# Moving convolution taps, a table load, a key unit and the pool scale in a two-layer decoder trunk

## The diff under test

In the two b units and the k units VectorE's taps are dealt out anew (layer 1: 2 taps ahead of the product with the sigmoid and 10 in place of 5 behind it; layer 2: 1 tap ahead of it). ScalarE's first instruction uses Sigmoid in place of Square, and in layer 2 a small Sigmoid stands behind the copy of the first key unit, ahead of unit b. Of the 48 products of that key unit, 39 keep their place and 9 (`range(5, KC)` of the second half) go behind the projection a; its copy moves with them, and VectorE's `mix_lo` goes ahead of the split of a later weight unit. The pool scale is applied to the gates by eight ScalarE copies in each layer, and VectorE's two products per bank with scale and gate become one product of 128 x 512.

```diff
-            a.activation(unused[:, 0:1], ones[:, 0:1], ACT.Square)
+            a.activation(unused[:, 0:1], ones[:, 0:1], ACT.Sigmoid)
...
+                    if j < 4:                                  # ScalarE, unit gate
+                        act.wait_ge(gate_ready, 8 * L + j + 1)
+                        for c in (2 * j, 2 * j + 1):
+                            a.activation(gates[:, c, :], gates[:, c, :], ACT.Copy,
+                                         scale=col(PS0, L, KC, c)).then_inc(gate_scaled, 1)
...
-                if kind == "k":
-                    act.wait_ge(*full(("k", L, j)))
-                    a.activation(kT[:, 2 * j:2 * j + 2, :], ...)
-                    if (L, j) == (1, 0):
-                        for b in range(4):
-                            mix_hi(1, b)
+                if (kind, L, j) == ("a", 1, 0):
+                    k_copy(1, 0)
+                    a.activation(unused[:, 1:2], ones[:, 0:1], ACT.Sigmoid)
+                if (kind, L, j) == ("k", 1, 0):
+                    for b in range(4):
+                        mix_hi(1, b)
+                elif kind == "k":
+                    k_copy(L, j)
...
+                if (kind, L, j) == ("k", 1, 0):                # VectorE, now ahead of lo(n + 2)
+                    for b in range(4):
+                        mix_lo(1, b)
                 if n < NA - 1 and (kind, j) not in (...):
                     lo(n + 2)
...
                 if kind == "b":
+                    if j:
+                        conv_taps(L, 2 - L)
                     dve.wait_ge(sig_b, 2 * L + j + 1)
...
-                    conv_taps(L, 5)
+                    conv_taps(L, 10 if (L, j) == (0, 1) else 5)
...
                 if kind == "wpool":
+                    dve.wait_ge(gate_scaled, KC * L + KC)
                     for b in range(4):
+                        gp = gates[:, 2 * b:2 * b + 2, :]
                         dve.wait_ge(*full(("wpool", L, b)))
-                        for c in range(2):
-                            k = 2 * b + c
-                            v.scalar_tensor_tensor(gates[:, k, :], bk(("wpool", L, b))[:, c * S:c * S + S],
-                                                   col(PS0, L, KC, k), gates[:, k, :], ALU.mult,
-                                                   ALU.mult).then_inc(zp_ready, 1)
+                        v.tensor_tensor(gp, bk(("wpool", L, b))[:, :].rearrange("p (c s) -> p c s", c=2), gp,
+                                        ALU.mult).then_inc(zp_ready, 2)
...
+            def k_part(n, c, chunks):                          # TensorE
+                ps = claim(("k", 1, 0)) if (c, chunks[0]) == (0, 0) else bk(("k", 1, 0))
+                cs = slice(c * P, c * P + P)
+                for k in chunks:
+                    ins = mm3(ps[:, c * S:c * S + S], wh[:, k, cs], wl[:, k, cs], mTh[:, k, :], mTl[:, k, :],
+                              k == 0, k == KC - 1)
+                if (c, chunks[-1]) == (1, KC - 1):
+                    done(ins, ("k", 1, 0))
...
                     first_unit(n, L)
                     if L == 0:
                         other_vectors()
+                    else:
+                        k_part(n - 1, 1, range(5, KC))
...
+                elif (kind, L, j) == ("k", 1, 0):
+                    pe.wait_ge(mT_lo, 16)
+                    k_part(n, 0, range(KC))
+                    k_part(n, 1, range(5))
+                    mix_T(1, lambda t: (xn_ready, 2 * XN["mix", 1] + t + 1))
```

More of the change, by code:

```diff
@@ L398, in trunk @@
             "conv_silu", "s_hi", "s_lo"))
-        pool_tail = sem("pool_tail")
+        pool_tail, gate_scaled = sem("pool_tail"), sem("gate_scaled")
         zc_ready, z_ready, z_hi, z_lo, x_add, kT_ready, v_ready, qT_ready = (sem(n) for n in (
@@ L925, in v_copies, with k_copy @@
                                  ACT.Copy).then_inc(v_ready, 1)
+            def k_copy(L, j):
+                act.wait_ge(*full(("k", L, j)))
+                a.activation(kT[:, 2 * j:2 * j + 2, :], bk(("k", L, j))[:, :].rearrange("p (c s) -> p c s", c=2),
+                             ACT.Copy).then_inc(kT_ready, 1)
             def copy_hi(out, in_, full_label, s):
@@ L983, in _ @@
                                      scale=gcol("mem", ML, c)).then_inc(mT_hi, 1)
-                if kind == "k":
-                    act.wait_ge(*full(("k", L, j)))
-                    a.activation(kT[:, 2 * j:2 * j + 2, :],
-                                 bk(("k", L, j))[:, :].rearrange("p (c s) -> p c s", c=2),
-                                 ACT.Copy).then_inc(kT_ready, 1)
-                    if (L, j) == (1, 0):
-                        for b in range(4):
-                            mix_hi(1, b)
+                if (kind, L, j) == ("a", 1, 0):
[6 more added lines that the diff above has]
+                    k_copy(L, j)
                 if (kind, j) == ("v", 0):
@@ L1349, in _ @@
                 if kind == "wpool":
+                    dve.wait_ge(gate_scaled, KC * L + KC)
                     for b in range(4):
+                        gp = gates[:, 2 * b:2 * b + 2, :]
                         dve.wait_ge(*full(("wpool", L, b)))
-                        for c in range(2):
-                            k = 2 * b + c
-                            v.scalar_tensor_tensor(gates[:, k, :], bk(("wpool", L, b))[:, c * S:c * S + S],
-                                                   col(PS0, L, KC, k), gates[:, k, :], ALU.mult,
-                                                   ALU.mult).then_inc(zp_ready, 1)
[L1358 to L1361, removed]
+                        v.tensor_tensor(gp, bk(("wpool", L, b))[:, :].rearrange("p (c s) -> p c s", c=2), gp,
+                                        ALU.mult).then_inc(zp_ready, 2)
+                if kind == "k" and (L, j) != (1, 0):
                     conv_taps(L, TAPS * CC if j == 3 else 8 + L)
@@ L1809, in feature_major @@
                         done(ins, lab)
+            def k_part(n, c, chunks):
+                wh, wl = split(n)
+                wh = wh.rearrange("p (k n) -> p k n", k=KC)
+                wl = wl.rearrange("p (k n) -> p k n", k=KC)
+                ps = claim(("k", 1, 0)) if (c, chunks[0]) == (0, 0) else bk(("k", 1, 0))
[5 more added lines that the diff above has]
+                    done(ins, ("k", 1, 0))
             def first_unit(n, L):
@@ L1915, in _ @@
                     feature_major(n, lambda i: (kind, L, j), mTh, mTl, KC, 256)
-                    if (L, j) == (1, 0):
-                        mix_T(1, lambda t: (xn_ready, 2 * XN["mix", 1] + t + 1))
                 elif kind == "cout":
```

## The computation

```python
h = rmsnorm(x, g_mix[i])
u_pool, v_conv, gate_logits = jnp.split(h @ w_in[i], split_at, axis=-1)
gate_pool, gate_conv = jnp.split(jax.nn.sigmoid(gate_logits), 2, axis=-1)
y_pool = causal_multiscale_pool(u_pool, w_pool[i], pool_scale[i])   # (pooled @ w_pool) * pool_scale
# conformer_conv: u = a * sigmoid(b); causal depthwise conv of 31 taps; layernorm; silu; @ w_conv_out
y_conv = conformer_conv(v_conv, w_dw[i], b_dw[i], conv_ln_g[i], conv_ln_b[i], w_conv_out[i])
x = x + (gate_pool * y_pool + gate_conv * y_conv) @ w_mix_out[i]
h = rmsnorm(x, g_xattn[i])
m = rmsnorm(mem, g_mem[i])
x = x + memory_cross_attention(h, m, w_xq[i], w_xkv[i], w_xo[i])
```

## Baseline

| what | value |
|---|---|
| median time | 1432.11 us |
| time of the profiled execution | 1431.22 us |
| its span | 1429.5 us |
| TensorE (PE) busy | 1413.3 us, 99% of the span |
| VectorE (DVE) busy | 1148.8 us, 80% |
| ScalarE (ACT) busy | 906.8 us, 63% |
| PE, DVE, ACT busy from 42 to 115 us (layer 1: a to k) | 73.00, 71.18, 32.60 of 73 us |
| PE, DVE, ACT busy from 115 to 153 us (layer 1: k to cout) | 36.50, 34.52, 21.77 of 38 us |
| PE, DVE, ACT busy from 425 to 517 us (layer 2: start to k) | 91.98, 80.11, 42.34 of 92 us |
| PE, DVE, ACT busy from 517 to 556 us (layer 2: k to cout) | 37.03, 37.55, 20.80 of 39 us |

### One profiled run, no edit

One profiled execution on the slowest core, in us unless ns is written; L12 is line 12 of the kernel. 1 busy time (PEld: TensorE's weight loads), 2 busy tenths in 40 slices (PEclk: granted clock), 3 DMA queues, 4 the chain that ended last, 5 costly groups with the idle time before them and its releaser, 6 DMA issues.

```text
span 1429.5 us, 20228 instructions
## 1 busy us (share of the span) xinstructions
PE 1413.3 (99%) x7573; PEld 1220.4 (85%) x7573; DVE 1148.8 (80%) x1052; ACT 906.8 (63%) x813; POOL 64.2 (4%) x97
## 2 busy tenths in 40 slices
PE   9999999999999999999999999999999999999997
PEld 8998898888889998988888888888888888888885
DVE  7999855554557999656888988888888888898997
ACT  6446455534445445555777777777777777777775
POOL 1004000000000002002300000000000000000200
PEclk9999999999999999999999999999999999999999
DMA  9566944555655554538999999999999999999990
GB/s 311 172 202 204 340 179 152 189 188 180 201 179 177 178 167 156 194 133 329 396 399 388 392 378 378 396 360 404 389 368 392 368 391 395 360 393 386 379 390 31
DMA packets 189226, 413.18 MB, mean 289 GB/s; under 512 B 8846, under 2 KB 94190, under 8 KB 189166
## 3 DMA queue, kind: packets, MB, share of 16 engines
q1 hardware_dynamic: 184366, 398.41, 77.1%
q0 software_dynamic: 3328, 12.58, 2.3%
q10 hardware_dynamic: 1472, 1.34, 0.3%
HBM read 397.10 MB, written 15.20 MB: 288 GB/s over the span
## 4 chain that ended last, share of the span: by engine, by line
PE 86%; issue 6%; DVE 4%; ACT 2%; DMA 1%; POOL 1%; DVEq 0%; POOLq 0%; SPq 0%; ACTq 0%
PE bank L1718 27%; PE bank L1720 27%; PE bank L1719 27%; PE bank L2137 1%; DVE WL L1213 1%; PE bank L2028 1%; PE bank L2047 1%; DVE arena L1277 1%; ACT WH L883 1%; DMA xrows<-ysb 0%; PE bank L2144 0%; DMA xs<-in_x 0%; PE bank L1762 0%; DVE arena L1355 0%; DVE WL L1608 0%
## 5 line engine op out<-in xcount | busy, mean ns | idle before, releaser
L1608 DVE TENSOR_TENSOR WL<-arena,WH 128x2048 fp32r<-128x2048 f32 x261 | 594.6, 2292 | 78.6 <-ACT WH L1138 77.4
L1138 ACT ACTIVATE WH<-arena 128x2048 fp32r<-128x2048 f32 x261 | 500.8, 1919 | 127.0 <-PE bank L1720 127.0
L1718 PE MATMUL bank<-WH,XH 128*128 128x512 f32 x1008 | 396.7, 394 | 0.3 <-DVE WL L1608 0.3
L1720 PE MATMUL bank<-WH,XL 128*128 128x512 f32 x1008 | 392.9, 390 | 0.0
L1719 PE MATMUL bank<-WL,XH 128*128 128x512 f32 x1008 | 392.3, 389 | 0.0
L1213 DVE TENSOR_TENSOR WL<-arena,WH 128x2048 fp32r<-128x2048 f32 (+1 forms) x108 | 246.1, 2280 | 97.8 <-ACT WH L883 97.8
L883 ACT ACTIVATE WH<-arena 128x2048 fp32r<-128x2048 f32 (+1 forms) x109 | 206.1, 1894 | 70.2 <-PE bank L1720 63.0
L1720 PEld LDWEIGHTS bank<-WH,XL 128*128 128x128 f32 x1008 | 189.2, 188 | 40.0
L1718 PEld LDWEIGHTS bank<-WH,XH 128*128 128x128 f32 x1008 | 189.3, 188 | 39.1 <-issue 1.3
L1719 PEld LDWEIGHTS bank<-WL,XH 128*128 128x128 f32 x1008 | 189.4, 188 | 38.1
L1718 PE MATMUL bank<-XH,WH 128*128 128x256 f32 x592 | 168.2, 284 | 1.7 <-ACT arena L924 1.3
(11 more groups left out here) (273 smaller groups left out, 1338.5 us busy)
## 6 DMA issues: line engine op xcount, KB each, us to landing
arena<-in_w_moe_gu SPq DMA_DIRECT2D x128, 1024.0 KB, 6.8
arena<-in_w_moe_down SPq DMA_DIRECT2D x88, 1024.0 KB, 8.4
arena<-in_w_moe_gu SPq DMA_DIRECT2D x96, 512.0 KB, 6.5
arena<-in_w_in SPq DMA_DIRECT2D x27, 1024.0 KB, 5.1
arena<-in_w_ffn_gu SPq DMA_DIRECT2D x44, 512.0 KB, 4.8
arena<-in_w_xkv SPq DMA_DIRECT2D x16, 1024.0 KB, 5.3
arena<-in_w_ffn_down SPq DMA_DIRECT2D x11, 1024.0 KB, 4.9
arena<-in_w_mix_out SPq DMA_DIRECT2D x8, 1024.0 KB, 5.3
```

Source lines behind the costliest of these rows:

```text
L1138: a.activation(WH[:, (NA + i) % HL, :], raw[s], ACT.Copy).then_inc(hi_ready, 1)
L1608: v.tensor_tensor(WL[:, (NA + i) % HL, :], raw[(i % NM) % RING_M], WH[:, (NA + i) % HL, :].bitcast(F32), ALU.subtract).then_inc(lo_ready, 1)
L1718: te.matmul(out, ah, bh, start=start, stop=False, skip_group_check=shared)
L1720: return te.matmul(out, al, bh, start=False, stop=stop, skip_group_check=shared)
```

## Measured

Run time stayed within half a per cent, down by 0.17%.

The changed kernel takes 1429.61 us (median of 21 executions, 1428.14 to 1431.83), the kernel before 1432.14 us in the same series (21 executions, 1431.20 to 1433.92). The ratio is 0.9983 with a 95% interval of 0.9977 to 0.9989: faster by 0.17%, 2.5 us.

What follows compares the result with a forecast made beforehand. TensorE, busy 99% of the span, was taken to set the end, so only its own waits can be won. Channel sums 0.5 + 0.4, pool scale 0.6 and hidden gaps 0.3 gave 1.8 us, so 1430.3 us, range 1428.6 to 1432.0.

Steps and rivals of the forecast that it cites:

- a change of less than 0.2%: Whole kernel: within 0.2% had chance 0.75, faster by over 0.2% 0.20, slower by over 0.2% 0.05.
- TensorE's own waits for the sum and for the pool product's bank: TensorE's winnable waits: 1.8 us in two for the channel sum, 0.7 us in two for the pool product's bank.
- The seven taps taken from the last key unit of layer 1: Layer 1 channel sum: 2.79 us of taps move into VectorE's earlier idle time, so TensorE's whole 0.5 us wait goes.
- The one tap of layer 2: Layer 2 channel sum: one moved tap is worth 0.4 us of the 1.3 us wait, and 0.9 stays.
- The pool scale: Pool products: three take 2.07 us against six in 2.36, removing about 0.3 us in each layer, 0.6 in all.
- 0.3 us of hidden gaps: Layer 2's start: no wait is seen; the split key unit wins 0.3 us of gaps hidden between matmuls.
- The table load of 1.28 us: ScalarE's way to the sigmoid: the load comes off it, but TensorE waits for no sigmoid, so 0.
- The value copies: Copies of the value product: TensorE's two waits, 1.3 us, stay because the change leaves their chain alone.
- Slower, if ScalarE's scalings push VectorE back: Layer 1 gate units: weight halves 1.2 us later per gate, TensorE waits 3 us more, 1435 us; slower by over 0.2%: 0.05.
- A gain ahead of the router counts in full at the end: Unstated step: the 1.8 us of gains in layers 1 and 2 was taken in full off the end time.

## Looking back

### Why the prediction was right, and where a step of it missed

The main cause: TensorE, busy 99% of the time, waited in few places for VectorE's conv and pool work, and the change shortened just these waits. The taps dealt out earlier took 1.44 us off TensorE's way to the router, and the pool scale on ScalarE another 1.44 us, each measured with that part alone; together with the rest the whole change took 2.83 us off, once the earlier landing of x in that execution (0.35 us) is left out. The measured gain is 2.5 us of 1432.1, 0.17%. The forecast was a gain of 1.8 us, to 1430.3 us in a range of 1428.6 to 1432.0, most likely a change of less than 0.2%; 1429.61 us lies inside it. That its sum came this near is in part luck: the taps and the pool scale were put 1.4 us too low together, and 0.3 us were counted for the key unit, which won nothing.

- *TensorE's own waits for the sum and for the pool product's bank are what can be won: right.* With the key unit and the table loads alone TensorE's starts up to the router moved by at most 0.1 us, apart from the landing of x.
- *The seven taps taken from the last key unit of layer 1 remove a wait of 0.5 us there: the mechanism right, the term mis-sized.* With the taps alone it measured 1.04 us. The wait itself was 0.64 us, and the variance product behind it had a wait of its own that the profile does not draw (a step of 0.42 us between starts where 0.23 is usual). GpSimd's pooling starts behind the last tap and slows VectorE's additions of two tensors (0.7 us alone, 1.23 us beside it); with the taps earlier it is done before the variance needs them. The products restarting behind the two waits cost the rest, 0.2 us.
- *The one tap of layer 2 is worth 0.4 us: right.* With the taps alone it measured 0.41 us, and the wait for the sum that is left is 0.9 us as forecast.
- *The pool scale removes 0.3 us in each layer: the mechanism right, and of the gains the term that missed most.* With the pool scale alone it measured 0.73 and 0.74 us. The forecast set six old products of VectorE, 2.36 us, against three new ones at 0.69 us each, 2.07 us. But 0.69 us is how long one is drawn; they start 0.60 us apart (four took 2.48 us), so three took 1.88 us where six old ones took 2.44 us, and the bank came free 0.56 us sooner. TensorE's drawn idle time at the bank, 0.33 us, seemed to bear the small figure out. Products of 256 columns start 0.12 us apart and are drawn 0.28 us long, so 0.15 us of that pause were covered, and the restart took 0.07 us more. The first mix product, 0.16 us late behind the same slower pool products, was not counted at all.
- *0.3 us of hidden gaps go at the start of layer 2 with the split key unit: wrong.* With the key unit, its copy and the table loads alone nothing was won, -0.12 to -0.09 us from one key unit to the next, and the kernel took 1431.88 us, ratio 0.9992 (0.9983 to 1.0002). The table load of 1.28 us left ScalarE's way to the sigmoid at no gain, as forecast.
- *The value copies keep their 1.3 us: right.* They wait for a chain that starts at TensorE's own variance product.
- *Slower, if ScalarE's scalings push VectorE back: did not happen.* With the pool scale alone ScalarE's weight halves came 0.85 us later in the gate units of layer 1, and the channel sum did not move.
- *A gain ahead of the router counts in full at the end, which the forecast took without saying so: right at a like clock only.* Spans at a like mean clock are 2.5 to 3.1 us shorter with the change, in two different series. From one profiled execution to the other only 0.6 of 3.2 us were left, as in the changed kernel's the granted clock fell to half for 6.8 us in the router stage. The kernel before has executions at as low a mean clock too (19 of 33 at 0.996 or less, with spans near 1432 us, against 1429.5 us at 0.998), so the drop is not shown to be a cost of the change, but it blurs a gain of this size: two executions of one kernel differ by as much as the two kernels.

Whether the change makes this drop more or less frequent stays open: nine of 21 executions against 19 of 33 at 0.996 or less, from different series, do not tell. Three more filling products (products whose results are not used) at each of two places of the router stage did not prevent it.

### What to carry to other kernels

Size a wait of TensorE by the steps between starts ahead of it and across it, and not by the idle time that is drawn: a pause shorter than the drawn overhang of the product ahead is not shown at all, and here the drawn idle time held about half of the gain. The same goes for VectorE's products: the drawn length of one, times their number, overstates how long a run of them takes. When VectorE work moves, look at what GpSimd is released by it, since that moves the stretch in which VectorE's two-tensor operations are slow. For gains below about 3 us, compare executions at a like granted clock, or the starts of the same instruction in two traces ahead of the first clock change.

### What the runs showed of the hardware

In the whole change's profiled execution TensorE's granted clock fell from 2.4 to 1.2 GHz in the middle of filling products of 512 columns, behind about 4.5 us of transposes and 8-column products in which it counted as busy throughout; with the pool scale alone it fell already among the 8-column products. It fell too with six more filling products among these. One execution of the same kernel may have a lower mean clock and the next not. Between the first router product and the first weight product behind the gather the drop cost 2.4 us in the whole change, 2.1 us with the pool scale alone (both 6.8 us long) and 0.7 us with the taps alone (3.4 us long). A 128x256 addition on VectorE took 0.43 us alone and 2.00 us beside a GpSimd addition, and one of 128x512 took 0.70 and 2.38 us.
